# Inverting the diagonal blocks of the delta rule: one 128-partition transpose each way, with ScalarE's copies to and from a packed form

## The edit

The four transposes each way become one that covers all 128 partitions. For that the diagonal blocks must lie one behind the other in each partition. A new tile `near` [128, 32, 32] holds them: ScalarE copies the four diagonal blocks of a set into it, one instruction for each quadrant (`near_kept`, 32 copies of 32 partitions x 128 elements), and VectorE transposes `near` into `cutL`. After the substitution VectorE transposes `cutT` into `cutL`, and ScalarE copies from there into the diagonal blocks of `rows` (`rows_of`), eight matrices of one token block in four instructions of 32 partitions x 256 elements. The places of these copies in ScalarE's order are in the diff. `turn_rows_of` waits for the copies of its token block (`rows_in`), and SP's load of `tB1` for those of all four. `near` lies behind `grown`, within the place of `tB1`.

```diff
--- before.py
+++ after.py
@@ -194,7 +194,7 @@
 
 
 STAGES = {
-    "dve": ("hx_ready", "sbq_rows", "g_ready", "gc_ready", "decay_kept", "inverses_back", "gq_conv", "own_floor", "own_parts", "gz_ready", "merged0", "merged1", "g2_ready0", "g2_ready1", "fold_ready", "root_ready", "htok_ready"),
+    "dve": ("hx_ready", "sbq_rows", "g_ready", "gc_ready", "decay_kept", "inverses_turned", "gq_conv", "own_floor", "own_parts", "gz_ready", "merged0", "merged1", "g2_ready0", "g2_ready1", "fold_ready", "root_ready", "htok_ready"),
     "pe": ("mean", "ba_turned", "g_sums", "decays_turned", "gq_turned", "own_sums", "own_keys", "o_done", "go_turned", "branch_gdn_done0", "merged_turned0", "branch_gdn_done1", "merged_turned1", "out2_done", "g2_turned0", "g2_turned1", "x_sums", "wq_done0", "g2_spread", "q_turned0", "wq_done1", "q_turned1", "wq_done2", "q_turned2"),
     "act": ("lam_exp", "q_squared", "sbq_ready", "ob_ready", "own_decay0", "own_decay1", "gq_silu", "go_parts", "merged_kept0", "merged_kept1", "g2_kept0", "g2_kept1", "x_squared", "q_kept0", "q_parts0", "q_kept1", "q_parts1", "q_kept2", "q_parts2"),
 }
@@ -362,7 +362,8 @@
         B.update(over([("past_k", half, F32), ("sbt", [P, 2, S], F32), ("sbL", [P, 2, S], F32), ("sba", [P, 2, S], F32), ("qrow", [P, D], F32)]))
         B.update(over([("past_k2", half, F32), ("qsq", [P, D], F32)]))
 
-        B.update(over([("past_d", [P, 4, 8, S], F32), ("cutL", [P, NB, NB], F32), ("cutT", [P, NB, NB], F32), ("grown", [P, NB // 4 * NB], F32)]))
+        B.update(over([("past_d", [P, 4, 8, S], F32), ("cutL", [P, NB, NB], F32), ("cutT", [P, NB, NB], F32), ("grown", [P, NB // 4 * NB], F32),
+                       ("near", [P, NB, NB], F32)]))
 
         B.update(over([("ring", [P, RING, 2 * D], F32),
                        ("work", [P, 256], F32), ("cand", [P, 256], F32), ("v12", [P, 2, TOPK], F32), ("i12", [P, 2, TOPK], U32),
@@ -917,8 +918,7 @@
 
             def turn_rows_of(tb, c):
 
-                if tb == 0:
-                    E.after("inverses_back")
+                E.at("rows_in", tb + 1)
                 for x in range(4):
                     mm = turn(ps[Y_BANK[c]][:, col(x)], R(2 * tb + c)[:, x])
                 mm.then_inc(sems("gd_Y"), 1)
@@ -1281,7 +1281,26 @@
                     E.wait("gd_v")
                     act.activation(G[c]["vc"], bank4(2 + c), ACT.Copy).then_inc(sems("gd_vc"), 1)
 
+            quarter = lambda q: slice(NB * q, NB * q + NB)
+
+            def near_kept(s):
+
+                E.at("gd_near", s + 1)
+                for q in range(P // NB):
+                    ins = act.activation(B["near"][quarter(q), 4 * s:4 * s + 4, :], R(s)[quarter(q), :, quarter(q)], ACT.Copy)
+                ins.then_inc(sems("near_kept"), 1)
+
+            def rows_of(tb):
+
+                n = slice(8 * tb, 8 * tb + 8)
+                for q in range(P // NB):
+                    ins = act.activation(B["rows"][quarter(q), n, quarter(q)],
+                                         B["cutL"][quarter(q), :, n].rearrange("p i n -> p n i"), ACT.Copy)
+                ins.then_inc(sems("rows_in"), 1)
+
             for s in range(SETUPS):
+                if s >= 3:
+                    near_kept(s - 3)
                 if s >= SETUPS - 2:
                     E.at("gd_rows", 2 * s + 1)
                     act.activation(er(s % 2), bank4(ROW_BANKS[s % 2][0])[:, :, P - OWN:P], ACT.Exp).then_inc(stage(f"own_decay{s % 2}"), 1)
@@ -1289,14 +1308,19 @@
                 act.activation(G[s % 2]["X"], G[s % 2]["X"], ACT.Exp).then_inc(sems("gd_dTe"), 1)
                 if s == HALF:
                     keep_past(0)
+            near_kept(SETUPS - 3)
             keep_past(1)
+            near_kept(SETUPS - 2)
             keep_turned_values(0)
+            near_kept(SETUPS - 1)
             keep_turned_keys(0)
             keep("gate_sb", B["msb"], ACT.Sigmoid)
             keep("z", B["zs"], ACT.Silu)
-
+            E.after("inverses_turned")
+            rows_of(0)
             keep_T()
             keep_X(0, 0)
+            rows_of(1)
             E.after("gq_conv")
             act.activation(B["gqo"][:], B["gqo"][:], ACT.Silu).then_inc(stage("gq_silu"), 1)
             E.after("gq_silu")
@@ -1304,6 +1328,8 @@
             keep_T()
             keep("gate_gdn", B["gg"], ACT.Sigmoid)
             keep_X(0, 1)
+            rows_of(2)
+            rows_of(3)
             tile_ready(E, TILE["branch_sb"] + KB - 1 - CHAIN_TILES)
             act.activation(B["nv"][:], ps[OWN_BANK["branch_sb"]][:, :], ACT.Copy).then_inc(sems("fill_out"), 1)
             for tb in range(TB):
@@ -1565,11 +1591,8 @@
                     below_diagonal(s - 1)
 
             L, T = B["cutL"][:], B["cutT"][:]
-            E.at("gd_near", SETUPS)
-            at = lambda q: slice(NB * q, NB * q + NB)
-            for q in range(P // NB):
-                ins = v.transpose(out=L[at(q)], in_=B["rows"][at(q), :, at(q)].rearrange("p n c -> p c n"))
-            chain(ins)
+            E.at("near_kept", SETUPS)
+            chain(v.transpose(out=L, in_=B["near"][:].rearrange("p n c -> p c n")))
             chain(v.tensor_scalar(T, L, -1.0, None, ALU.mult))
             chain(v.memset(T.rearrange("p i j -> p (i j)")[:, 0::NB + 1], 1.0))
             for j in range(1, NB - 1):
@@ -1577,9 +1600,7 @@
                 grown = B["grown"][:, 0:left[1] * j].rearrange("p (i k) -> p i k", k=j)
                 chain(v.tensor_tensor(grown, L[:, j + 1:NB, j:j + 1].to_broadcast(left), T[:, j:j + 1, 0:j].to_broadcast(left), ALU.mult))
                 chain(v.tensor_tensor(T[:, j + 1:NB, 0:j], T[:, j + 1:NB, 0:j], grown, ALU.subtract))
-            for q in range(P // NB):
-                ins = v.transpose(out=B["rows"][at(q), :, at(q)].rearrange("p n i -> p i n"), in_=T[at(q)])
-            ins.then_inc(stage("inverses_back"), 1)
+            v.transpose(out=L, in_=T).then_inc(stage("inverses_turned"), 1)
 
             def new_rows(tb, lv, c):
 
@@ -1766,7 +1787,7 @@
                 if p == 3:
                     for n in range(OWN_FIRST + RAWS, OWN_FIRST + 2 * RAWS):
                         load_tile(n, n + 2 * PAIRS)
-            sp.wait_ge(stage("inverses_back"), STAGE["inverses_back"][1])
+            sp.wait_ge(sems("rows_in"), TB)
             tail_weights(sp, 3)
             sp.wait_ge(sems("tile_done"), OWN_FIRST + RAWS + 2 * PAIRS - 2)
             tail_weights(sp, 1)
```

## The program it belongs to

```python
L = jnp.where(strict, jnp.einsum('bhnid,bhnjd->bhnij', k_beta, kc) * decay, 0.0)
T = lax.linalg.triangular_solve(eye + L, jnp.broadcast_to(eye, L.shape),
                                left_side=True, lower=True, unit_diagonal=True)
v_corr = jnp.einsum('bhnij,bhnjd->bhnid', T, v_beta)
k_cumdecay = jnp.einsum('bhnij,bhnjd->bhnid', T, k_beta * jnp.exp(gc)[..., None])
```

## The kernel as it stood

| | us |
|---|---|
| median of 3 runs | 1458.35 (1456.6 to 1459.11) |
| profiled execution, its own time | 1458.93 |
| span of the slowest core (1) in it | 1457.1 |
| spans of all cores | 1449.5 to 1457.1 |
| VectorE busy | 935.4 (64%) |
| ScalarE busy | 405.9 (28%) |
| TensorE busy | 1282.2 (88%) |

### Its profile

One profiled execution on the slowest core, in us unless ns is written; L12 is line 12 of the kernel. 1 busy time (PEld: TensorE's weight loads), 2 busy tenths in 40 slices (PEclk: granted clock), 3 DMA queues, 4 the chain that ended last, 5 costly groups with the idle time before them and its releaser, 6 DMA issues.

```text
span 1457.1 us, 16355 instructions; the slowest of 8 cores (1449.5 to 1457.1 us)
## 1 busy us (share of the span) xinstructions
PE 1282.2 (88%) x6127; PEld 942.2 (65%) x6127; DVE 935.4 (64%) x1445; ACT 405.9 (28%) x878; POOL 701.9 (48%) x430
## 2 busy tenths in 40 slices
PE   3999999999999999999999999999995998535665
PEld 2877787787678788888888777788841894101000
DVE  5799874553396999999522733374789333885443
ACT  3210453323322211212111220453240451233222
POOL 2555445664275677677666544553360330333330
PEclk9999999999999999999999999999998999765555
DMA  6222212321122222332322224321178426799997
GB/s 213 85 90 79 78 62 75 120 88 58 44 88 74 99 95 93 102 100 88 102 92 96 87 73 144 116 73 58 63 267 284 146 100 218 251 333 331 343 336 258
DMA packets 46895, 200.46 MB, mean 138 GB/s; under 512 B 4448, under 2 KB 5728, under 8 KB 38624
## 3 DMA queue, kind: packets, MB, share of 16 engines
q1 hardware_dynamic: 36176, 129.45, 26.8%
q0 software_dynamic: 9216, 67.11, 13.5%
q10 hardware_dynamic: 1424, 2.85, 0.7%
HBM read 199.13 MB, written 0.26 MB: 137 GB/s over the span
## 4 chain that ended last, share of the span: by engine, by line
PE 50%; DVE 24%; DMA 12%; issue 8%; POOL 4%; ACT 3%; DVEq 0%; ACTq 0%; POOLq 0%
DMA sb_ring<-in_experts,sb_expert 11%; PE banks L1825 10%; PE banks L1827 10%; PE banks L1826 10%; DVE sb_sq L2540 7%; DVE sb_tmp L2550 3%; DVE sb_sq L2538 2%; PE banks L724 2%; POOL sb_wL L1802 1%; DVE sb_zL L613 1%; PE banks L1971 1%; PE banks L454 1%; PE banks L1874 1%; PE banks L939 1%; DMA sb_params<-in_params 1%
## 5 line engine op out<-in xcount | busy, mean ns | idle before, releaser
L1802 POOL TENSOR_TENSOR sb_wL<-sb_raw,sb_wH 128x1024 fp32r<-128x1024 f32 x159 | 386.1, 2428 | 402.3 <-PE banks L1827 374.1
L1825 PE MATMUL banks<-sb_hH,sb_wH 128*128 128x512 f32 x696 | 279.2, 401 | 7.0 <-DVE sb_hL L613 3.1
L1827 PE MATMUL banks<-sb_hH,sb_wL 128*128 128x512 f32 x696 | 272.8, 392 | 0.0
L1826 PE MATMUL banks<-sb_hL,sb_wH 128*128 128x512 f32 x696 | 272.5, 391 | 0.0
L1797 POOL TENSOR_SCALAR sb_wH<-sb_raw 128x1024 fp32r<-128x1024 f32 x159 | 202.4, 1273 | 54.8 <-DMA sb_raw<-in_weights 54.8
L1156 PE MATMUL banks<-sb_ring,sb_pick 128*64 128x512 f32 x256 | 107.5, 957 | 78.7 <-ACT sb_pick L1368 78.6
L1825 PEld LDWEIGHTS banks<-sb_hH,sb_wH 128*128 128x128 f32 x696 | 131.5, 189 | 42.2 <-issue 5.2
L1813 POOL DMA_INDIRECT sb_ring<-in_experts,sb_expert x64 | 65.3, 1020 | 178.1 <-PE banks L1156 102.5
L1827 PEld LDWEIGHTS banks<-sb_hH,sb_wL 128*128 128x128 f32 x696 | 131.5, 189 | 28.2
L2540 DVE SCALAR_TENSOR_TENSOR sb_sq<-sb_uab,sb_params,sb_sq 128x512 f32<-128x512 f32 x88 | 147.5, 1676 | 3.1
L1826 PEld LDWEIGHTS banks<-sb_hL,sb_wH 128*128 128x128 f32 x696 | 131.7, 189 | 27.1 <-issue 1.4
(11 more groups left out here) (461 smaller groups left out, 2386.8 us busy)
## 6 DMA issues: line engine op xcount, KB each, us to landing
sb_raw<-in_weights SPq DMA_DIRECT2D x173, 512.0 KB, 3.3
sb_pairs<-in_weights SPq DMA_DIRECT2D x17, 1024.0 KB, 10.2
sb_tA<-in_weights SPq DMA_DIRECT2D x4, 2048.0 KB, 11.4
sb_tB<-in_weights SPq DMA_DIRECT2D x2, 2048.0 KB, 12.9
sb_tC<-in_weights SPq DMA_DIRECT2D x2, 2048.0 KB, 11.2
sb_xT<-in_xT SPq DMA_DIRECT2D x2, 512.0 KB, 8.4
sb_xT<-in_xT ACTq DMA_DIRECT2D x2, 512.0 KB, 9.3
sb_memT<-in_memT SPq DMA_DIRECT2D x1, 1024.0 KB, 21.5
```

What stands on the lines that cost most here:

```text
L1802: nc.gpsimd.tensor_tensor(wL[:, n % LOS, :], raw[:, t % RAWS, :], wH[:, n % HIS, :].bitcast(F32), ALU.subtract).then_inc(sems("weights_lo" ...
L1825: pe.matmul(out, hi, H, start=start, stop=False)
L1826: pe.matmul(out, hi, L, start=False, stop=False)
L1827: return pe.matmul(out, lo, H, start=False, stop=stop)
```

## A guess before measuring

The bound was the path of transposes in, substitution, transposes back and convolution to TensorE at 1131.46. Saving 11.65 us less 2.0 lost at ScalarE gives 9.6 us: 1448.8 us against a median of 1458.35, range 1445.8 to 1451.8.

## Measured

The kernel now needs 0.57% less time.

The changed kernel takes 1450.24 us (median of 6 executions), the kernel before 1458.73 beside it: a ratio of 0.9943, interval 0.9932 to 0.9955, 8.3 us less by the ratio. Forecast were 9.6 us and 1448.8. The profiled execution took 1450.29, its slowest core 1448.5.

A forecast was written before the change was run, and what follows sets the result against it.

The forecast's parts named there:

- rival 2: ScalarE's copies are dearer: key_state 0.75 us late, start late by 3.4, saving 7.5, 1450.9 us; chance 8%.
- Path: Transposes in, substitution, transposes back, convolution, then TensorE's first branch_sb tile at 1131.46.
- Transpose in: VectorE before the substitution: four transposes of 7.91 us become one of 1.96, saving 5.95 us.
- Rival 3: The one transpose goes quadrant by quadrant, saves nothing, and ScalarE's wait remains: 2.0 us slower, 1460.4; chance 4%.
- Transpose back: VectorE after the substitution: four transposes of 7.60 us become one of 1.90, saving 5.70 us.
- second price, 1.22: Transpose back without a step at 1.22 us, as 1024 contiguous elements take, instead of 1.90.
- Start late: ScalarE's near_kept copies delay the transpose in from 1083.63 to 1085.65: 2.0 us lost, 1.8 to 3.4 at the bounds.
- Copies out at no cost: rows_of(2) and (3) ahead of the sb_nv copy: 2.5 us within idle time and cover, cost 0 up to 0.5 a copy.
- the sum by the rule: By the 16-byte line rule: transpose back at 1.22, copies out starting every 0.44 us, about 10.3 us saved in all.
- Cost 0 for rows_of(0) and (1), and for SP's queue: rows_of(0) has 3.02 us to spare on TensorE, rows_of(1) 2.36 us of ScalarE idle time, the loads 40 us of cover.
- Rival 1 (clock): Less standing gives TensorE a higher clock at the branch_sb tile and updates: 1.6 us more, 11.2 saved, 1447.2; chance 15%.
- Rival 4: Gain swallowed later: a transfer that does not move with the engines holds TensorE behind 1131, about 1458; chance 3%.

The follow-up runs named there:

- in_half: Kernel before with only the copies in and one transpose in, four transposes back as before, no copies out; ratio 1.0075 to the kernel before, repeated at 1.0009 and 1455.7 us.
- out_half: Kernel before with only one transpose back and ScalarE's copies out, four transposes in as before; ratio 0.9978 to the kernel before, 1455.0 us.
- nv_first: Changed kernel with the copies out of the third and fourth token blocks behind the copy into sb_nv; ratio 1.0004 to the kernel before, 1449.9 us.
- the probe: Changed kernel plus nine groups of four ScalarE copies in idle time, differing in partitions, size and step; total time not of interest.
- step_moved: Changed kernel, but the transpose back writes with the 128-byte step and the copies out read without one; 1450.6 us from one execution of 4.
- near_early: Changed kernel with near_kept(4) behind the second own_decay copy and near_kept(7) ahead of the eight value copies; ratio 1.0042 to the kernel before.

## Looking back

### Why the prediction was right or wrong

The total, 1450.24 where 1448.8 stood, is in the range, and the forecast was 1.4 us too fast. The measured time lies nearer to rival 2's 1450.9 than to the forecast's own. By steps:

- *Path.* Right: transposes in, substitution, transposes back, convolution, branch_sb tile. in_half and out_half take it apart, and the parts add up.
- *Transpose in.* Forecast was a saving of 5.95 by the nearest row; 5.96 was measured. Rival 3 (quadrant by quadrant) falls with it.
- *Transpose back.* Forecast was 5.70 by the nearest row; 6.36 was measured. The nearest row had a step, the new instruction has none, and I stayed with the row though the difference was in view. The prediction's second price, 1.22, was the better one for this term: 1.25 was measured, and 1.92 with a step. By the Trainium skill (SBUF — State Buffer, "Specifications (TRN2)"), lines have 16 bytes, full bandwidth needs two hits per line, and each cross to a new line pays, so that float32 read with a step of 8 bytes would run at full bandwidth and with 16 bytes would not. The runs agree: a copy takes 0.42 and 0.64 at these two steps.
- *Start late.* Forecast were 2.0 us (1.8 to 3.4); 2.83 were measured. The term mis-sized is the price of four copies in a row: 0.95 forecast, 1.25 measured. The single copy was right (0.29 and 0.304); that they overlap was read from copies over 128 partitions, and the probe shows that those over 32 don't. Three such groups stand on the way, so the 0.30 that each takes longer makes up the 0.83.
- *Copies out at no cost.* This step failed. Forecast were 0.41 a copy, a start every 0.30, cover up to 0.5 us each; measured 0.64, a start every 0.65, so eight take 5.2 against 4.05 of cover, 1.2 too many, and key_state waits 1.07. It is what the forecast named as a sign of being wrong, and rival 2's mechanism: 0.75 late at 0.6 us a copy. The bound of 1.55 times was right for a copy; the start interval was not, in the sum by the rule either (0.44 there).
- *Cost 0 for rows_of(0) and (1), and for SP's queue.* For SP's queue it held: the load of tB1 starts at 1137.68 on core 5, and TensorE's first tile that reads sb_tA, which is loaded behind it, starts at 1203.0 without a wait for a DMA. DMAs still release tiles of the fill up to 1112.20 (core 5) and 1115.06 (core 0), as one did at 1111.61 on core 0 before, and none behind the turned rows. For the copies it held on six of eight cores: on core 0 the branch_sb tile is still released by sb_gqo after 1.43 us. rows_of(0) put 2.67 us and not 1.35 between transpose and turned rows; on cores 1 and 5 nothing released the branch_sb tile, TensorE itself came last, and 1.2 us later (the fill of 3.68 us above, 2.14 on core 0; granted clock 0.50, below). The 3.02 us to spare, read on core 1, was 1.4 to 2.0 on five of the eight cores.
- *Rival 1 (clock).* In part: the branch_sb tile takes 1.08 and the updates 2.05 on all cores, as it said. But on some cores the clock falls elsewhere, at the fill and in key_state, and the total shows none of the 1.6 us.

The errors went both ways: +0.66 for the transpose back, -0.83 for the start; what remains is the 1.2 us at key_state. That the first two nearly cancel, so that the 9.6 us are there at the branch_sb tile, is luck: without the 0.66 the gain by the ratio, 8.3, would have been about 7.6, which is rival 2's 7.5. Rival 4 falls by nv_first.

### What to carry to other kernels

Price a new instruction by the nearest row with the same step in bytes, not only the same shape; in a layout change look which side reads or writes with a large step (0.64 at 16 bytes against 0.42 at 8, for 256 elements), and who pays for it: step_moved and the changed kernel differ only in that. A row of small copies on another engine is sized by its start interval, and that has to be read from copies over as many partitions. When a stall is taken away, look at the second-to-last arrival: here TensorE and its weight pairs came 0 to 2.8 us ahead of the turned rows, and of a gain of 1.5 us ahead of them at most 1.1 was left, on two cores, and on two others a loss, because eight other copies were held back.

### What the runs showed of the hardware

- ScalarE copies over 32 partitions, one quarter after the other, start every 0.32 us where the same copies over 128 partitions start every 0.20, at 0.30 a copy. By the Trainium skill (ScalarE: Activation LUTs, "What ACT_TABLE_LOAD costs"), consecutive ones overlap by about 0.093 us. The groups over 128 partitions agree (0.10), those over 32 don't, and the measurement decides.
- After the waits of 1.89 and 1.06 us TensorE of core 5 went on at the lower of its two levels (1.2 GHz, 0.50); core 0, which had stood 0.63 and 1.07, at the full one. The stretches of the changed kernel (us, busy PE, PEld, DVE, ACT, POOL, granted clock, DMA share, GB/s), first on core 5 at the turned rows, between, and at key_state:

```profile
1115.20:1121.00 5.80, 5.80 (x17) 2.62 (x18) 5.26 (x21) 1.20 (x2) 0.00 (x0) 0.50 0.85 305
1133.00:1138.00 5.00, 4.36 (x43) 3.51 (x42) 0.91 (x3) 4.88 (x9) 0.60 (x1) 1.00 0.01 3
1138.40:1142.00 3.60, 3.58 (x17) 3.60 (x18) 1.46 (x2) 0.00 (x0) 1.04 (x1) 0.53 0.49 139
```

  and on core 0 at the same two places:

```profile
1116.80:1122.00 5.20, 5.11 (x32) 3.07 (x32) 4.70 (x19) 1.74 (x4) 0.91 (x1) 1.00 0.99 404
1138.80:1141.00 2.20, 2.20 (x20) 2.20 (x21) 1.01 (x2) 0.00 (x0) 1.00 (x2) 1.00 0.41 39
```

  The same 16 matmuls of key_state took 2.02 on four cores and 3.21 to 3.65 on the others; without the wait, in nv_first, 2.00 on all. The length of the wait alone does not decide it: core 6 stood 2.75 us ahead of the turned rows and its fill of eight matmuls took 2.51, core 5 stood 1.89 and took 3.68.
- A third level of the clock is seen beside the two. In these stretches of near_early (same columns) core 4 stays at 0.81, after the same 3.7 us of standing that core 0 has:

```profile
core 0: us, PE busy (x) PEld busy (x) DVE busy (x) ACT busy (x) POOL busy (x), PEclk, DMA share, GB/s
...
1110.00:1200.00 90.00, 82.23 (x684) 70.42 (x686) 36.18 (x81) 48.81 (x103) 25.16 (x20) 0.99 0.52 186
...
core 4: us, PE busy (x) PEld busy (x) DVE busy (x) ACT busy (x) POOL busy (x), PEclk, DMA share, GB/s
...
1110.00:1200.00 90.00, 86.69 (x591) 74.26 (x588) 30.81 (x72) 46.52 (x99) 25.15 (x20) 0.81 0.48 162
```

  By the Trainium skill (TensorE: Matmul & The Clock Gate, "Seeing it yourself"), a limit on the peak current takes a whole die to 13/16 of the clock, that is 0.8125. The level agrees, and in this execution of near_early cores 4 to 7, a whole die, had it. But it can take a pair of cores alone: from 1130 to 1200 us in in_half's profiled execution core 6 had 0.81 while core 4 of the same die had 1.00. What sets it off, and whether an edit makes it likelier, stays open.
